# Output projection run inside the sliding and dilated attention; latent maxima transposed a step later, one key buffer filled ahead of head 0

**Profile.** How to read it: one execution, slowest core, us unless ns; L and a number is a source line. 1 busy time by engine, 2 the same in 40 slices (tenths; PEclk the granted TensorE clock), 3 DMA queues, 4 the chain that set the end, 5 groups by cost and what they waited for, 6 DMA issues and landing times. The chain is left out here.

```text
span 3278.3 us, 40595 instructions
## 1 busy us (share of the span) xinstructions
PE 2800.1 (85%) x15482; PEld 2292.4 (70%) x15482; DVE 1188.4 (36%) x2518; ACT 986.9 (30%) x1420; POOL 387.4 (12%) x413
## 2 busy tenths in 40 slices
PE   5999799987499999999469997878597976899997
PEld 3887566677489999999457885667596743555577
DVE  4443511132233333333441323655232134444522
ACT  4223311122033343333341431322313232343431
POOL 0000300000200000000200532241200000112120
PEclk9999899998599999999779998888898887999998
DMA  3110452031099999999652755555512200000121
GB/s 88 39 51 8 176 222 58 13 103 61 2 366 343 342 343 347 346 345 342 207 157 91 213 160 125 145 124 127 133 39 63 74 19 0 7 11 15 35 91 58
DMA packets 301516, 450.12 MB, mean 137 GB/s; under 512 B 81147, under 2 KB 175099, under 8 KB 301260
## 3 DMA queue, kind: packets, MB, share of 16 engines
q1 hardware_dynamic: 257728, 319.82, 30.7%
q0 software_dynamic: 28768, 98.59, 9.1%
q10 hardware_dynamic: 14892, 29.97, 2.4%
HBM read 355.92 MB, written 92.19 MB: 137 GB/s over the span
## 5 line engine op out<-in xcount | busy, mean ns | idle before, releaser
L1280 PE MATMUL ps<-moe_xT,moe_wg 128*128 128x128 f32 x2048 | 251.3, 276 | 1.0 <-DVE moe_xT L1328 1.0
L1280 PE MATMUL ps<-moe_xT,moe_wu 128*128 128x128 f32 x2048 | 250.3, 275 | 0.0
L1280 PEld LDWEIGHTS ps<-moe_xT,moe_wg 128*128 128x128 f32 x2048 | 242.9, 193 | 4.0 <-issue 1.4
L1280 PEld LDWEIGHTS ps<-moe_xT,moe_wu 128*128 128x128 f32 x2048 | 239.8, 193 | 0.0
L155 DVE TENSOR_TENSOR moe_wd_parts<-moe_wd,moe_wd_parts 128x1024 fp32r<-128x1024 f32 x128 | 148.5, 1220 | 114.5 <-ACT moe_wd_parts L1309 114.5
L2804 PE MATMUL ps<-lattn_pT,c_v 128*65 128x512 f32 (+3 forms) x384 | 156.7, 504 | 0.0
L2843 ACT ACTIVATE lattn_pT<-ps 128x512 f32<-128x512 f32 (+1 forms) x160 | 92.0, 576 | 177.5 <-PE ps L2790 176.3
L148 PE MATMUL ps<-ab_h,abp_w 128*128 128x512 f32 x336 | 135.1, 402 | 3.5 <-DVE abp_w L155 3.5
L149 PE MATMUL ps<-ab_h,abp_w 128*128 128x512 f32 x336 | 134.4, 400 | 0.0
L150 PE MATMUL ps<-ab_h,abp_w 128*128 128x512 f32 x336 | 134.3, 400 | 0.0
L2017 PE MATMUL ps<-att_qx,att_kx 65*128 65x256 f32 (+1 forms) x512 | 114.9, 358 | 18.3 <-DMA att_qx<-att_RF 15.9
(11 more groups left out here) (502 smaller groups left out, 6655.2 us busy)
## 6 DMA issues: line engine op xcount, KB each, us to landing
moe_wg<-in_w_e_gate_dram SPq DMA_DIRECT2D x128, 512.0 KB, 4.9
moe_wu<-in_w_e_up_dram SPq DMA_DIRECT2D x128, 512.0 KB, 4.7
moe_wd<-in_w_e_down_dram SPq DMA_DIRECT2D x128, 512.0 KB, 10.2
y_rows<-merge_zero POOLq DMA_DIRECT2D x49, 512.0 KB
y_rows<-moe_y ACTq DMA_DIRECT2D x32, 512.0 KB, 5.7
qk_parts<-abp_high POOLq DMA_DIRECT2D x58, 256.0 KB, 12.5
qk_parts<-abp_full POOLq DMA_DIRECT2D x58, 256.0 KB, 12.3
abp_raw<-in_ab_w_in_dram SPq DMA_DIRECT2D x22, 512.0 KB, 5.1
```

The lines of the kernel that those rows point to most:

```text
L1280: mm = pe.matmul(ps[:, which, f * P:(f + 1) * P], w[:, k, f * P:(f + 1) * P], xT[:, k, :], start=(k == 0 and f == 0), stop=(k == KT - 1), ...
```

**Old kernel.**

| | us |
|---|---|
| median of three executions | 3285.44 |
| profiled execution | 3280.04 |
| its span in the trace | 3278.3 |
| TensorE busy in the span | 2800.1 (85%) |
| VectorE, ScalarE, GpSimd busy | 1188.4, 986.9, 387.4 |
| last score product of the sliding and dilated attention begins | 2339.5 |
| its last copy of accumulators out of PSUM begins | 2342.5 |
| its last gating on GpSimd begins | 2354.3 |
| output products of this layer begin, the last begins | 2376.2, 2469.7 |
| key products of the latent attention begin | 2761.9 |
| its first score product begins, its last begins | 2787.4, 3156.8 |

**Task.**

```python
def swa_dilated_layer(h, w_in, sinks, w_out, rel_bias):
    ...
    oa, _ = banded_attention(qa, ka, va, bias_a, band_a, sinks)
    outs, lses = [], []
    for window, dil in B_CONFIGS:
        ...
        o, lse = banded_attention(to_strided(qb, dil), to_strided(kb, dil),
                                  to_strided(vb, dil), bias_b, band_b)
        outs.append(from_strided(o, b, s, dil))
        lses.append(from_strided(lse, b, s, dil))
    wts = jax.nn.softmax(jnp.stack(lses), axis=0)
    ob = jnp.sum(wts[..., None] * jnp.stack(outs).astype(jnp.float32), axis=0).astype(h.dtype)
    o = jnp.concatenate([oa.reshape(b, s, A_WIDTH), ob.reshape(b, s, B_WIDTH)], axis=-1)
    return (o * jax.nn.silu(z)) @ w_out

def mla_layer(h, positions, w_in, q_norm, w_qb, kv_norm, w_kvb, w_out):
    ...
    def attend_block(args):
        qn, qp, blk = args
        sc = (jnp.einsum('bqhd,bkhd->bhqk', qn, k_nope)
              + jnp.einsum('bqhr,bkr->bhqk', qp, k_pe)).astype(jnp.float32) * scale
        qpos = blk * BLOCK + jnp.arange(BLOCK)
        sc = jnp.where(kpos[None, :] <= qpos[:, None], sc, -jnp.inf)
        p = jax.nn.softmax(sc, axis=-1).astype(v.dtype)
        return jnp.einsum('bhqk,bkhd->bqhd', p, v)
    ...
    return (o * jax.nn.silu(z)) @ w_out

def second_block(x, ...):
    for layer in range(DEPTH_2):
        h = rmsnorm_2(x, norm_w[layer])
        ...
        x = x + y
    return rmsnorm_2(x, final_norm)
```

**Modification.** The helpers of the latent projection stand further up, unchanged, and `ab_attention` calls them too: weights are loaded and split during the last four heads, rows of `oT` are split as soon as their two heads are gated, and TensorE multiplies the first 256 columns tile by tile of the sum. The split parts lie in memory that the attention has done with. `project_add` is no longer called there. In the same stage the shift rows of a group of four heads are asked for four groups earlier, the antidiagonal is built ahead of the first loads, pairs of query and key tiles from the ninth on are loaded by ScalarE's queue in place of GpSimd's, and two of them load no keys, as the buffers hold the same ones. In the latent attention a head's maxima are transposed with the next head's key products, the maxima of tiles 0 and 1 share a step, and of the three key buffers only the first gets its rotary rows before head 0.

```diff
@@ -1645,7 +1645,121 @@
...
+def out_bank(ps, u):
+
+    if u < NT:
+        return ps[:, 4 + u // 2, (u % 2) * OUT_N:(u % 2 + 1) * OUT_N]
+    return ps[:, u % 8, 0:OUT_N]
+
+
+def multiply_out(pe, ps, O):
+
+    def product(u, k):
+        t, w = u % NT, O["w"][(u // NT) % 2]
+        cols = slice(t * P, (t + 1) * P)
+        return multiply_split(pe, out_bank(ps, u), (O["high"][k][:, cols], O["low"][:, k, cols]), (w[:, 0, k, :], w[:, 1, k, :]), k == 0 and (u >= NT or u % 2 == 0), k == KT - 1 and (u >= NT or u % 2 == 1))
+
+    pe.wait_ge(O["w_split"], 2)
+    for k in range(KT):
+        pe.wait_ge(O["m_split"], k + 1)
+        for u in range(NT):
+            mm = product(u, k)
+            if k == KT - 1 and u % 2:
+                mm.then_inc(O["done"], 2)
+    for u in range(NT, OUT_CHUNKS * NT):
+        if u % NT == 0:
+            pe.wait_ge(O["w_split"], 2 * (u // NT) + 2)
+        if u >= 2 * NT:
+            pe.wait_ge(O["added"], u - 7)
+        elif u >= NT + 4:
+            pe.wait_ge(O["added"], 2 * (u - NT - 4) + 2)
+        for k in range(KT):
+            mm = product(u, k)
+        mm.then_inc(O["done"], 1)
+
+
...
+        square_sum(act, K, t, O["raw"][:, t % 2, :, :].rearrange("p k n -> p (k n)"), O["summed"])
+
+
+def ab_attention(nc, K, va, va_at, oT, oT_at, vb_dram, G_dram, parts, den_dram, sinks, w_out, x_dram):
@@ -1688,6 +1810,9 @@
         s_made, add_done, e_done, v_made, copied_out, den_out, den_in, inverted, inv_out, inv_in, scaled, pooled = [sc.sem(n) for n in
             ("s_made", "add_done", "e_done", "v_made", "copied_out", "den_out", "den_in", "inverted", "inv_out", "inv_in", "scaled", "pooled")]
+        row_bytes = S * 4
+        O = output_projection(nc, sc, oT_at, [va_at, va_at + row_bytes] + [T2_at + i * row_bytes for i in range(4)] + [T1c_at, selden_at], pq_at, [pk_at, T1_at])
+
         def strided(ap, c):
             return ap.rearrange("p (m r) -> p r m", r=STRIDES[c])
@@ -1767,7 +1892,7 @@
             return max(g for g in range(NG) if groups[g][0] == H and groups[g][3][0][0] == c) + 1
         entry_end = [config_end(H, c) for H, c in entries]
-        EARLY, LEAD = 16, 6
+        EARLY, LEAD, ROWS_LEAD = 16, 6, 4
         step_items = [[] for g in range(NG)]
         for G, H0, H1, skip in ((1, 0, 8, EARLY), (2, 8, 12, 0)):
             todo = list(range(group_end[G - 1] + skip, group_end[G]))
@@ -1779,10 +1904,15 @@
         invert_at = {last_of[H] + INVERT_LAG: H for H in range(HEADS_ALL)}
         scale_at = {last_of[H] + SCALE_LAG: H for H in range(HEADS_ALL)}
         END = NG + SCALE_LAG
+        LAST_QUAD = head_starts[A_HEADS + 4]
+        out_loads_at = {LAST_QUAD + 3 * p: p for p in range(4)}
+        out_weights_at = {LAST_QUAD + 4 + 3 * p: p for p in range(4)}
+        out_rows_at = {LAST_QUAD + 15 + 2 * k: k for k in range(6)}
+        out_rows_at[last_of[A_HEADS + 5] + SCALE_LAG + 4] = 6
         tiles_at = {entry_end[e - RING]: e for e in range(RING, len(entries))}
         row_at = [[] for g in range(NG)]
         for e in range(RING, len(entries)):
-            group_start = head_starts[A_HEADS + 4 * ((entries[e][0] - A_HEADS) // 4)] if entries[e][0] >= A_HEADS else 0
+            group_start = head_starts[A_HEADS + 4 * ((entries[e][0] - A_HEADS) // 4)] - ROWS_LEAD if entries[e][0] >= A_HEADS else 0
             row_at[max(entry_end[e - RING], group_start)].append(e)
         VALUE_SETS = 12
         values_at = {config_end(A_HEADS + 2 * ((m - VSETS) // 3) + 1, (m - VSETS) % 3) + 2: m for m in range(VSETS, VALUE_SETS)}
@@ -1804,6 +1934,25 @@
         def shifts(G, c):
             tile, b = {(1, 0): (RF, 32), (1, 1): (RF, 0), (1, 2): (RF, 96), (2, 0): (RF, 64), (2, 1): (RR, 64), (2, 2): (RR, 32)}[G, c]
             return tile[b:b + 4, :]
+
+        def keys_loaded(k):
+            return not 2 <= k < 4
+
+        POOL_PAIRS = 8
+        p1_loaded_late = [sc.sem("p1_loaded_late0"), sc.sem("p1_loaded_late1")]
+
+        def pair_loaded(k):
+            return (p1_loaded if k < POOL_PAIRS else p1_loaded_late)[k % 2]
+
+        def load_pair(engine, k):
+            if k >= 2:
+                engine.wait_ge(p1_taken, pair_end[k - 2])
+            H, c = pairs[k]
+            engine.dma_start(pq[:, k % 2, :].bitcast(F32), parts[part_of(q_place(H)[0], c), 0, :, :]).then_inc(pair_loaded(k), 16)
+            if keys_loaded(k):
+                for j in range(2):
+                    rows = slice(j * HD, (j + 1) * HD)
+                    engine.dma_start(pk[rows, k % 2, j, :].bitcast(F32), parts[part_of(k_place(H)[0], c), 0, rows, :]).then_inc(pair_loaded(k), 16)
         with nc.Block() as block:
             @block.sync
@@ -1905,28 +2054,29 @@
                         inv_store(last_of.index(g - INVERT_LAG))
                     if g - INVERT_LAG - 1 in last_of:
                         inv_load(last_of.index(g - INVERT_LAG - 1))
+                    if g in out_loads_at:
+                        sp.wait_ge(p1_taken, len(items))
+                        load_out_weights(sp, O, w_out, out_loads_at[g])
+                for t in range(NT):
+                    sp.dma_start(K["X"][:, t, :], x_dram[t * P:(t + 1) * P, :]).then_inc(O["x_loaded"], 16)
+                for p in range(4, 2 * OUT_CHUNKS):
+                    load_out_weights(sp, O, w_out, p)
+                sp.wait_ge(O["x_loaded"], 16 * NT)
             @block.gpsimd
             def _(pool):
-                def load_pair(k):
-                    if k >= 2:
-                        pool.wait_ge(p1_taken, pair_end[k - 2])
-                    H, c = pairs[k]
-                    pool.dma_start(pq[:, k % 2, :].bitcast(F32), parts[part_of(q_place(H)[0], c), 0, :, :]).then_inc(p1_loaded[k % 2], 16)
-                    for j in range(2):
-                        rows = slice(j * HD, (j + 1) * HD)
-                        pool.dma_start(pk[rows, k % 2, j, :].bitcast(F32), parts[part_of(k_place(H)[0], c), 0, rows, :]).then_inc(p1_loaded[k % 2], 16)
-
-                load_pair(0)
-                load_pair(1)
+                pool.memset(anti[:, :], 0.0).then_inc(antis, 1)
+                pool.wait_ge(antis, 1)
+                pool.affine_select(out=anti[:, :], in_=anti[:, :], compare_op=ALU.not_equal, fill=1.0, base=1 - P,
+                                   pattern=[[1, P]], channel_multiplier=1).then_inc(antis, 1)
+                load_pair(pool, 0)
+                pool.wait_ge(antis, 2)
                 for b in range(2):
                     for j in range(2):
                         pool.memset(pk[(1 - j) * HD:(2 - j) * HD, b, j, :].bitcast(F32), 0.0).then_inc(pk_zero, 1)
                         pool.wait_ge(pk_zero, 2 * b + j + 1)
-                pool.memset(anti[:, :], 0.0).then_inc(antis, 1)
-                pool.wait_ge(antis, 1)
-                pool.affine_select(out=anti[:, :], in_=anti[:, :], compare_op=ALU.not_equal, fill=1.0, base=1 - P,
-                                   pattern=[[1, P]], channel_multiplier=1).then_inc(antis, 1)
+                    if b == 0:
+                        load_pair(pool, 1)
                 sel = rc[0:A_HEADS, :].rearrange("p (h n) -> p h n", n=P)
                 pool.memset(sel, 0.0).then_inc(sel_set, 1)
@@ -1940,14 +2090,11 @@
                 pool.wait_ge(ones_set, 1)
                 pool.memset(vb[:, 0:2, :, HD:2 * HD], 1.0).then_inc(ones_set, 1)
                 for k in range(2, 7):
-                    load_pair(k)
+                    load_pair(pool, k)
                 pool.wait_ge(flipped, 2 * len(jobs))
                 pool.memset(vb[:, 2:4, :, HD:2 * HD], 1.0).then_inc(ones_set, 1)
-                load_pair(7)
+                load_pair(pool, 7)
                 for g in range(END + 1):
-                    for n in step_items[g] if g < NG else ():
-                        if n + 1 in pair_end[6:-2]:
-                            load_pair(pair_end.index(n + 1) + 2)
                     if g in scale_at:
                         H = scale_at[g]
                         rows = slice((H % 2) * HD, (H % 2 + 1) * HD)
@@ -1981,7 +2128,7 @@
                     if what == "two":
                         k = max(j for j in range(len(pair_first)) if pair_first[j] <= n)
                         if n == pair_first[k]:
-                            pe.wait_ge(p1_loaded[k % 2], 48 * (k // 2 + 1))
+                            pe.wait_ge(pair_loaded(k), 16 * sum(3 if keys_loaded(j) else 1 for j in range(k % 2 if k < POOL_PAIRS else POOL_PAIRS + k % 2, k + 1, 2)))
                         if n == 0:
                             pe.wait_ge(pk_zero, 4)
                         r, i = units
@@ -2082,6 +2229,9 @@
                             maxima_item(n)
                     if g >= 2:
                         values(g - 2)
+                pe.wait_ge(add_done, NG)
+                pe.wait_ge(copied_out, HEADS_ALL - 2)
+                multiply_out(pe, ps, O)
             @block.scalar
             def _(act):
@@ -2104,6 +2254,18 @@
```

(146 more changed lines are left out.)

67 lines of the change are left out of this document (17 added, 50 removed).

**Forecast.** TensorE was taken to set the time, its own waits being what can be won back: 28 + 13 + 4 + 4 + 15 + 4 = 68 us, less 5 for returning waits, 63 us. Predicted 3222 us, range 3204 to 3243.

**Outcome.** Faster: a run takes 2.5% less time than it did.

The kernel after takes 3196.8 us in the median (3195.65 to 3209.62) against 3283.35 us; the ratio is 0.9745, with a 95% interval of 0.9718 to 0.9772. The profiled execution took 3197.04 us, its span is 3195.3 us, 83.0 us shorter than the span before. The median is outside the range predicted, on its fast side.

What follows compares the result with a forecast made beforehand.

Steps and rivals of the forecast that it cites:

- the sum: TensorE's waits taken off at their own length: 28 + 13 + 4 + 4 + 15 + 4 = 68 us, less 5.
- Latent maxima transposed a step later: Latent layer: the transposes' 20.7 us wait for maxima goes nearly whole, VectorE's pace may take a quarter back: 14 to 16.
- The first twelve heads: Sliding and dilated layer: 13 us from shift rows asked for earlier, 4 from query and key loads on ScalarE's queue.
- the shift rows: Sliding and dilated layer: asked for four groups earlier, they hide most of the 15.9 us wait on their DMA; 13 summed.
- the pairs: Sliding and dilated layer: query and key loads on ScalarE's queue, two key loads fewer, win perhaps 4 of 13.1 us.
- The join: Sliding and dilated layer's output projection: early products over seven of eight tiles win about 28 of the 33.8 us wait.
- given back: Waits returning under another name, VectorE's splits of weights and rows among the score additions first: 5 us taken off.
- the strongest way to slower: Last heads' splits and loads stall both score buffers, and bunched maxima hold TensorE: about 3300 us; slower had chance 0.02.
- The small terms: Key buffer filled ahead of head 0, 4 us summed, and the wait on GpSimd's antidiagonal, 4 us summed.
- Filling one key buffer ahead of head 0: Latent layer: moves four VectorE instructions behind head 0, worth 4 to 5 of the 6.7 us wait.
- The stretch ahead of the first scores, with the antidiagonal first: Sliding and dilated layer: the 9.9 us wait on GpSimd's antidiagonal loses perhaps 4, since the strips must still land.

**Why the prediction was too cautious.**

The forecast was 63 us faster, to 3222 us, at the best to 3204; the kernel got 86.6 us faster in the medians, and 83.0 us in the profiled spans. The direction and the places were right. What failed was the price of a wait: the sum took each wait of TensorE off at its own length and put the half-speed stretch behind it at nothing.

**Main cause.** The change takes away half-clock stretches of TensorE, and not only waits. The same 15482 products take 2762.5 us in place of 2800.1, at a mean granted clock of 0.932 in place of 0.914: these 37.6 of the 83.0 us stand in no term of the sum. Idle time, all that the sum counted, fell by 45.4 us, less than the 63 forecast; alone it would have given about 3240 us, so the sum was too high in what it counted and left out more than that. The largest piece, 21.1 us, lies in the groups of the latent attention (from its first score product to its last). That the clock is a cost of its own there was shown by putting 112 unused products into the waits for the latent maxima in the old kernel, with nothing else moved: the granted clock of these groups rose from 0.94 to 0.99 and they took 355.8 us, not 369.6, although the unused products themselves took 22.0 us.

**Latent maxima transposed a step later: 14 to 16 us predicted, 26.2 us measured** (369.6 to 343.4 us). The sum took the 20.7 us of waiting for the maxima as the prize and a quarter off it for VectorE's pace. In fact waiting hardly fell: the transposes now wait 20.3 us for the low parts of the keys, and TensorE's idle time in the groups went from 32.9 to 27.8 us. The gain is 21.1 us of busy time, so this term came out on the right side for a reason it didn't have. Before, in ten of eleven such places, a wait (1.55 us in one of them), a transpose and another wait of 0.37 us were followed by a clock of 0.50, and the next head's keys took 3.43 us; after, one wait of 1.46 us leaves it at 1.00 and they take 1.93 us. With the old order put back alone, the groups took 363.5 us at a clock of 0.95, while the five traces with the new order lie between 343.1 and 343.7 us. The Trainium skill, page "TensorE: Matmul & The Clock Gate", section "HAM oscillation — how this bites in real kernels", describes such a loop, in which each round waits, restarts at the lower clock and pays for it again, for waits on DMA of some 3 to 5 us. The trace agrees with the loop, though the waits here are shorter: eleven falls in these groups before, behind the one at their start, and none after the change from 2737 us on.

**The first twelve heads: 17 us predicted (13 for the shift rows, 4 for the pairs), 32.6 us measured** (197.6 to 165.0 us). Of these, 18.2 us are idle time, close to the 17 forecast, and 14.4 us busy time, which the sum had at nothing. The second part is in part luck of the profiled execution: in four traces with these heads as in the kernel after they took 165.0 to 172.4 us, all with about 20 us idle. With the shift rows asked for late again alone, they took 188.4 us, with 15 us more idle time; with the pairs on GpSimd's queue again alone, 179.3 us, with 6 us more. The clock was lower in both, but the busy time, 153.4 and 153.3 us, is only just above the 145.5 to 152.6 us of the four. So the waits are shown here, and what the clock adds to them isn't settled in size.

**The join: 28 us predicted, 29.6 measured, and 5 us given back predicted, 16.4 measured.** The gap before the output products went as forecast: 127.5 us for wait and products became 97.9. But the splits now sit in the program of the last four heads, and these grew from 65.5 to 81.9 us. In the timeline after, a split of weights and a split of rows, with what TensorE does next:

```profile
2266.14 1.06 ACT L1680 ACTIVATE att_out_w<-att_out_raw 128x1024 fp32r<-128x1024 f32 x1 [1.99 <-DMA att_out_raw<-in_ab_w_out_dram]
2266.51 2.39 POOL L2108 TENSOR_TENSOR ab_oT<-ab_oT,att_cp 64x1024 f32<-64x1024 f32 x1
2267.23 2.75 DVE L155 TENSOR_TENSOR att_out_w<-att_out_raw,att_out_w 128x1024 fp32r<-128x1024 f32 x1 [3.75 <-ACT att_out_w L1680]
...
2270.73 2.05 PE L2164 MATMUL ps<-att_qx,att_kx 65*128 65x256 f32 x4 [3.77 <-DVE att_sT L2359]
...
2287.24 1.04 ACT L1692 ACTIVATE att_out_high<-ab_oT 128x1024 fp32r<-128x1024 f32 x1
2287.77 2.39 POOL L2108 TENSOR_TENSOR ab_oT<-ab_oT,att_cp 64x1024 f32<-64x1024 f32 x1
...
2288.31 2.93 DVE L155 TENSOR_TENSOR att_out_low<-ab_oT,att_out_high 128x1024 fp32r<-128x1024 f32 x1 [1.65 <-ACT att_out_high L1692]
...
2291.17 1.20 DVE L2359 TENSOR_TENSOR att_sT<-ps,att_T2d 128x512 f32<-128x512 f32 x3
...
2291.99 0.89 PE L2164 MATMUL ps<-att_qx,att_kx 65*128 65x256 f32 x3 [2.30 <-DVE att_sT L2359]
```

ScalarE makes the high part behind its exponential, VectorE idles until then (1.65 us for the rows), subtracts, and only then adds the next scores; with two score banks TensorE stops too: five waits, 10.3 us, and a clock of 0.92 in place of 0.97. The two longest of the five, 3.79 and 3.77 us, stand behind splits of weights, for which ScalarE had to wait for the weights' DMA (3.75 and 1.99 us) while VectorE idled 5.50 and 3.75 us; the split of rows above cost 2.30 us, the other two waits 0.5 us together. So most of the waiting stands behind weights that landed after the step that splits them; 1.5 us of the 3.77 and 1.7 us of the 2.30 are subtractions that took longer than the usual 1.23 us (see the last section). With the row splits alone put behind the last group, last heads and projection took 175.8 us in place of 179.8, and the two long waits behind weights stayed (3.1 and 4.2 us). Whether asking for the weights earlier would remove them was not tried. With the projection put back into a stage of its own alone, the last four heads took 65.4 us again, and heads, wait and projection 191.1 us: the join is worth 11.3 us net, half of what was forecast. This was the strongest way to slower that the prediction named, and it cost three times the 5 us taken off, without turning the result.

**The small terms.** Filling one key buffer ahead of head 0 gave 4.8 us (25.6 to 20.8 us; 4 predicted). It moved all six of VectorE's instructions for the rotary rows behind head 0's maxima, not four as the prediction has it. The stretch ahead of the first scores, with the antidiagonal first, became 4.7 us shorter (4 predicted), but that the number fits is luck: the wait of 9.9 us went and 10.3 us came back as waits for the bias strips and a tile of queries, so that idle time stayed at 28.4 and 28.7 us, and the gain is busy time at a higher clock. Neither was taken back alone.

The balance of the two profiled executions, from 63 to 83 us: first twelve heads 15.6 more than predicted, latent groups 11.2 more, join 1.6 more before the give-back and 11.4 less by it, small terms 1.5 more, stages that the change doesn't touch 1.5.

**What to carry to other kernels.**

Price a wait of TensorE by its length and by the granted clock of the stretch behind it: in the latent groups the sum of waits stayed almost as it was and 21 us were won all the same. Read the price from the stretch, and the stretch from more than one trace: the first twelve heads varied by 7 us between traces with the same program for them. When work is put into a running attention to fill a tail, see that its loads have landed before the step that uses them, and that neither engine of a copy and its subtraction waits for the other between two groups; otherwise the tail's gain is paid back in the groups (29.6 us won, 16.4 us paid here).

**What was not expected of the hardware.**

The clock falls on little, and not each time: in the kernel before, 1.55 us of waiting, a transpose and 0.37 us more were followed by a clock of 0.50, and so it was in ten of eleven such places of the latent groups; in the eleventh 1.51 and 0.37 us were not. A single wait of 1.80 us was followed by a fall there, one of 1.46 us after the change was not. What decides it is open.

Two of the subtractions in the last four heads took 2.75 and 2.93 us in place of 1.23. Both read two operands from SBUF and began while GpSimd multiplied (in the timeline above GpSimd runs from 2287.77 to 2290.16 us, the subtraction from 2288.31 to 2291.24), and both ended 1.1 us after GpSimd did, as if begun only then. A third, in the latent groups at 2997.45 us, took 2.49 us and also ended 1.1 us after GpSimd's multiplication. The other way round, a multiplication that GpSimd began at 2284.95 us, during a subtraction that ended at 2285.47 us, took 2.75 us where the median of its sixteen is 2.36. The Trainium skill, page "GPSIMD Engine Reference", section "1. Specifications", says that GpSimd shares its SBUF interfaces with VectorE and contends with instructions of two SBUF inputs; these instructions agree with that. No run here took GpSimd's work away to prove it.
